# Step sizes and sample edges of a state-space mixer, computed with one operand in PSUM

## The edit

The three earlier tokens (`conv_s`) are copied by ScalarE into bank 0 of `mp`, and the edges accumulate in bank 1 of it. Most intermediate rows of the step sizes lie in banks 0 to 3 of `mp` instead of `dts`. Two VectorE copies bring the step size and its running sum back to `dts`, ScalarE takes the Exp of the running sum twice, and the two memsets of `one_cum` move from the middle of the step sizes to behind the edges.

```diff
--- before.py
+++ after.py
@@ -279,7 +279,7 @@
 
 def ssd_steps(engine):
 
-    out = {"P": ["tok"], "V": ["x", "u", "dt", "small", "tok", (0, "cumd")], "A": ["e", "ln", "exps", "negated"]}[engine]
+    out = {"P": ["tok"], "V": ["edges", "x", "u", "dt", "small", "tok", (0, "cumd")], "A": ["edges", "e", "ln", "exps", "negated"]}[engine]
     for tb in range(3):
         if engine == "P":
             out += [(tb, "tr"), (tb, "cum", 0), (tb, "cum", 1), (tb, "y", 0), (tb, "cum", 2), (tb, "y", 1), (tb, "cum", 3),
@@ -1746,6 +1746,8 @@
                 for c in range(AHEAD):
                     weights(0, RING, b + AHEAD + c)
                 need(hn_v, ("rw", "done"))
+                arrived(act_, layer, "conv_here")
+                A_.mark(f(mp[:, 0, 0:CB * NS * 3], conv_s.rearrange("p a b c -> p (a b c)"), ACT.Copy), ss["A"], "edges")
                 act_.wait_ge(rw_saved, 1)
 
                 def silus(c):
@@ -1759,7 +1761,7 @@
                     act_.wait_ge(chunk_done, b + c + 1)
                     here = gp[:, (b + c) % RING]
                     if c == 0:
-                        f(dts[0:16, 1], here[0:16, 0:T], ACT.Identity, bias=PR("dt_bias", 0, 16)).then_inc(psum_free, 1)
+                        f(mp[0:16, 3, 0:T], here[0:16, 0:T], ACT.Identity, bias=PR("dt_bias", 0, 16)).then_inc(psum_free, 1)
                     else:
                         i = c - 1
                         if i >= 4:
@@ -1770,14 +1772,15 @@
                                 cv_first, i)
                     if c == 1:
                         need(V, "x")
-                        f(dts[0:16, 4], dts[0:16, 3], ACT.Exp, scale=-1.0)
+                        f(mp[0:16, 1, 0:T], mp[0:16, 2, 0:T], ACT.Exp, scale=-1.0)
                         A_.mark(f(dts[0:16, 9, 0:1], PR("a_log", 0, 16), ACT.Exp), A, "e")
                     if c == 2:
                         need(V, "u")
-                        A_.mark(f(dts[0:16, 6], dts[0:16, 5], ACT.Ln), A, "ln")
+                        A_.mark(f(dts[0:16, 6], mp[0:16, 2, 0:T], ACT.Ln), A, "ln")
                     if c == 6:
                         need(V, "dt")
-                        f(dts[0:16, TOKQ[3]], dts[0:16, TOKQ[3]], ACT.Exp)
+                        f(mp[0:16, 2, 0:T], dts[0:16, TOKQ[3]], ACT.Exp)
+                        f(mp[0:16, 0, 0:T], dts[0:16, TOKQ[0]], ACT.Exp)
                         A_.mark(f(dts[0:16, TOKQ[2]], dts[0:16, TOKQ[0]], ACT.Exp), A, "exps")
                     silus(c)
                 first_weights("fill_ssd")
@@ -2245,53 +2248,57 @@
             def edges():
 
                 w = lambda j, n: each(each(par[:, PF["conv_w"][0] + j * CB:PF["conv_w"][0] + (j + 1) * CB], NS), n)
-                V_(tt(edge, conv_s, w(0, 3), ALU.mult))
-                V_(tt(edge_part, conv_s[:, :, :, 1:3], w(1, 2), ALU.mult))
-                V_(tt(edge[:, :, :, 0:2], edge[:, :, :, 0:2], edge_part, ALU.add))
-                V_(tt(edge_part[:, :, :, 0:1], conv_s[:, :, :, 2:3], w(2, 1), ALU.mult))
-                V_(tt(edge[:, :, :, 0:1], edge[:, :, :, 0:1], edge_part[:, :, :, 0:1], ALU.add))
+                old, acc = (split(mp[:, k, 0:CB * NS * 3], CB, NS, 3) for k in (0, 1))
+                need(ss["A"], "edges")
+                dve.wait_ge(rw_saved, 1)
+                V_(tt(acc, old, w(0, 3), ALU.mult))
+                V_(tt(edge_part, old[:, :, :, 1:3], w(1, 2), ALU.mult))
+                V_(tt(acc[:, :, :, 0:2], acc[:, :, :, 0:2], edge_part, ALU.add))
+                V_(tt(edge_part[:, :, :, 0:1], old[:, :, :, 2:3], w(2, 1), ALU.mult))
+                V_(tt(acc[:, :, :, 0:1], acc[:, :, :, 0:1], edge_part[:, :, :, 0:1], ALU.add))
                 bias = par[:, PF["conv_b"][0]:PF["conv_b"][0] + CB]
-                V_(tt(edge, edge, each(each(bias, NS), 3), ALU.add))
+                V_.mark(tt(edge, acc, each(each(bias, NS), 3), ALU.add), ss["V"], "edges")
+                V_(nc.vector.memset(one_cum, 0.0))
+                V_(nc.vector.memset(one_cum[0:16], 1.0))
 
             def ssm_columns():
                 V, A = ss["V"], ss["A"]
                 D_ = lambda k: dts[0:16, k]
                 V_.restart()
-                arrived(dve, layer, "conv_here")
-                dve.wait_ge(rw_saved, 1)
                 edges()
                 dve.wait_ge(psum_free, RING + BASE["ssm"] + 1)
-                V_(ts(D_(2), D_(1), 0.0, None, ALU.max))
-                V_(ts(D_(3), D_(1), -1.0, None, ALU.mult))
-                V_.mark(tt(D_(3), D_(3), D_(1), ALU.max), V, "x")
+                x_, u_, v_, w_ = (mp[0:16, k, 0:T] for k in (3, 1, 2, 0))
+                V_(ts(D_(2), x_, 0.0, None, ALU.max))
+                V_(ts(D_(3), x_, -1.0, None, ALU.mult))
+                V_.mark(tt(v_, D_(3), x_, ALU.max), V, "x")
                 convolve(0)
                 need(A, "e")
-                V_.mark(ts(D_(5), D_(4), 1.0, None, ALU.add), V, "u")
+                V_.mark(ts(v_, u_, 1.0, None, ALU.add), V, "u")
                 convolve(1)
                 need(A, "ln")
-                V_(ts(D_(5), D_(5), 1.0, 1e-30, ALU.subtract, ALU.add))
-                V_(nc.vector.reciprocal(D_(5), D_(5)))
-                V_(stt(D_(6), D_(6), 1e-30, D_(5), ALU.add, ALU.mult))
-                V_(tt(D_(6), D_(6), D_(4), ALU.mult))
+                V_(ts(v_, v_, 1.0, 1e-30, ALU.subtract, ALU.add))
+                V_(nc.vector.reciprocal(v_, v_))
+                V_(stt(D_(6), D_(6), 1e-30, v_, ALU.add, ALU.mult))
+                V_(tt(v_, D_(6), u_, ALU.mult))
                 convolve(2)
-                V_(tt(D_(1), D_(6), D_(2), ALU.add))
-                V_(ts(D_(2), D_(1), dts[0:16, 9, 0:1], -1.0, ALU.mult, ALU.mult))
-                V_(nc.vector.tensor_tensor_scan(D_(0), K("reset128", 0, 16), D_(2), 0.0, ALU.mult, ALU.add))
-                cp, lp = (D_(k)[:, 0:TP].rearrange("p (c t) -> p c t", t=P) for k in (0, 7))
-                cs, ls = (D_(k)[:, TP:T].rearrange("p (c t) -> p c t", t=SL) for k in (0, 7))
-                V_(tt(lp, each(cp[:, :, P - 1], P), cp, ALU.subtract))
-                V_.mark(tt(ls, each(cs[:, :, SL - 1], SL), cs, ALU.subtract), V, "dt")
-                V_(nc.vector.memset(one_cum, 0.0))
-                V_(nc.vector.memset(one_cum[0:16], 1.0))
-                V_(copy(one_cum[32:48], D_(0)))
+                V_(tt(x_, D_(2), v_, ALU.add))
+                V_(copy(D_(1), x_))
+                V_(ts(w_, x_, dts[0:16, 9, 0:1], -1.0, ALU.mult, ALU.mult))
+                V_(nc.vector.tensor_tensor_scan(u_, K("reset128", 0, 16), w_, 0.0, ALU.mult, ALU.add))
+                V_(copy(D_(0), u_))
+                up, cp, lp = (v[:, 0:TP].rearrange("p (c t) -> p c t", t=P) for v in (u_, D_(0), D_(7)))
+                us, cs, ls = (v[:, TP:T].rearrange("p (c t) -> p c t", t=SL) for v in (u_, D_(0), D_(7)))
+                V_(tt(lp, each(up[:, :, P - 1], P), cp, ALU.subtract))
+                V_.mark(tt(ls, each(us[:, :, SL - 1], SL), cs, ALU.subtract), V, "dt")
+                V_(copy(one_cum[32:48], u_))
                 convolve(3)
                 convolve(4)
                 convolve(5)
                 need(A, "exps")
-                V_(tt(D_(7), D_(7), D_(1), ALU.mult))
+                V_(tt(D_(7), v_, D_(1), ALU.mult))
                 id16 = K("ident", 0, 16)[:, 0:16]
-                V_(tt(dg[0:16, 0:2], each(D_(8)[:, P - 1:TP:P], 16), rep(id16, 2), ALU.mult))
-                V_.mark(tt(dg[0:16, 2:], each(D_(8)[:, TP + SL - 1:T:SL], 16), rep(id16, NS), ALU.mult), V, "small")
+                V_(tt(dg[0:16, 0:2], each(w_[:, P - 1:TP:P], 16), rep(id16, 2), ALU.mult))
+                V_.mark(tt(dg[0:16, 2:], each(w_[:, TP + SL - 1:T:SL], 16), rep(id16, NS), ALU.mult), V, "small")
                 for i in range(6, CB):
                     convolve(i)
```

## The program it belongs to

```python
full = jnp.concatenate([conv_s.astype(odt), xbc], axis=1)      # conv_s: 3 earlier tokens of each sample
xbc = sum(full[:, j:j + t] * cw[j] for j in range(CONV_W)) + p['ssm_conv_b'][l]
xbc = jax.nn.silu(xbc.astype(f32))
...
dt = jax.nn.softplus(dt_raw.astype(f32) + p['ssm_dt_bias'][l])
a = -jnp.exp(p['ssm_a_log'][l].astype(f32))
y, ssm_new = ssd_chunked(xs, dt, a, bm, cm, ssm_s.astype(f32))

# in ssd_chunked, for each chunk of 128 tokens
cum = jnp.cumsum(dtc * a, axis=1)
y = y + jnp.einsum('bign,bghpn->bighp', cc, state) * jnp.exp(cum)[..., None]
last = cum[:, -1]
wts = jnp.exp(last[:, None] - cum) * dtc
```

## The kernel as it stood

| what | value |
|---|---|
| median of 3 runs | 3109.57 us (3106.17 to 3111.55) |
| the profiled execution | 3115.79 us, span 3114.1 us |
| busy over the span | PE 91%, DVE 56%, ACT 40%, POOL 17% |
| 645 to 700 us (ssm, first layer) | PE busy 44.70, DVE 47.71, ACT 31.05, POOL 30.32 of 55 us; granted clock 0.97 |
| 2190 to 2245 us (ssm, second layer) | PE 47.39, DVE 47.13, ACT 32.00, POOL 29.07 of 55 us; clock 0.94 |
| L2250, 128x192, mean of 2 | 2458 ns |
| L2266, 16x320, mean of 2 | 482 ns |
| L2269 and L2272, 16x320 | 1514 and 1432 ns |
| L2273, reciprocal, 16x320 | 2142 ns |
| L2241, convolution, 128x255 from a gemm bank, mean of 48 | 482 ns |
| POOL L733 (`w_low`) | 5.05 us for two from 649.62 us, 2.41 us from 659.05 us |

### Profiler output for the unedited kernel

The page is one execution under the profiler, slowest core; times in us unless marked ns, Lnnn a source line. Parts: engine busy times, 40 slices in busy tenths (PEclk is TensorE's granted clock), DMA queues, the critical chain, the costliest instruction groups (busy, mean ns, idle before and its releaser), DMA issues. The chain is left out here.

```text
span 3114.1 us, 63966 instructions
## 1 busy us (share of the span) xinstructions
PE 2844.1 (91%) x25694; PEld 2645.1 (85%) x25694; DVE 1755.5 (56%) x2645; ACT 1253.0 (40%) x1739; POOL 521.4 (17%) x341
## 2 busy tenths in 40 slices
PE   7998989989988999899999988989898899998997
PEld 7998888777787898799889978987787788887997
DVE  4444764586576565544354458445756766655443
ACT  4534522254323443444254355222542234434542
POOL 0003650054400000000000046401543000000000
PEclk9999999999998999899999999999999989998998
DMA  4444340135374466344344443401454554663443
GB/s 164 148 148 140 118 141 18 37 115 181 109 278 162 158 211 220 129 149 148 116 152 148 149 134 112 126 24 34 138 176 144 224 213 128 221 222 119 149 148 105
DMA packets 119694, 448.21 MB, mean 144 GB/s; under 512 B 13648, under 2 KB 23920, under 8 KB 111664
## 3 DMA queue, kind: packets, MB, share of 16 engines
q1 hardware_dynamic: 97920, 329.78, 32.9%
q0 software_dynamic: 21552, 115.34, 10.1%
HBM read 397.04 MB, written 48.02 MB: 143 GB/s over the span
## 5 line engine op out<-in xcount | busy, mean ns | idle before, releaser
L1532 ACT ACTIVATE w_high<-ring 128x1024 fp32r<-128x1024 f32 x598 | 631.8, 1057 | 761.1 <-PE gemm_banks L902 320.9
L898 PE MATMUL gemm_banks<-in_high,w_high 128*128 128x320 f32 (+1 forms) x2720 | 802.3, 311 | 26.9 <-ACT w_high L1532 14.7
L1936 DVE TENSOR_TENSOR w_low<-ring,w_high 128x1024 fp32r<-128x1024 f32 x436 | 532.7, 1222 | 477.4 <-ACT w_high L1532 476.7
L899 PE MATMUL gemm_banks<-in_low,w_high 128*128 128x320 f32 (+1 forms) x2720 | 794.7, 308 | 0.0
L733 POOL TENSOR_TENSOR w_low<-ring,w_high 128x1024 fp32r<-128x1024 f32 x162 | 414.0, 2564 | 968.1 <-ACT w_high L1532 966.6
L898 PEld LDWEIGHTS gemm_banks<-in_high,w_high 128*128 128x128 f32 x2720 | 514.3, 189 | 33.8 <-issue 14.7
L899 PEld LDWEIGHTS gemm_banks<-in_low,w_high 128*128 128x128 f32 x2720 | 514.1, 189 | 1.7
L902 PE MATMUL gemm_banks<-in_high,w_low 128*128 128x320 f32 (+1 forms) x2720 | 451.0, 308 | 6.9 <-POOL w_low L733 3.9
L902 PEld LDWEIGHTS gemm_banks<-in_high,w_low 128*128 128x128 f32 x2720 | 408.8, 189 | 9.9 <-POOL w_low L733 5.1
L947 PE MATMUL gemm_banks<-in_high,w_high 128*128 128x320 f32 x640 | 209.2, 339 | 21.8 <-DVE arena L2062 16.7
L974 PE MATMUL gemm_banks<-act_high,w_high 128*128 128x320 f32 x704 | 208.3, 309 | 2.6 <-DVE arena L1985 2.6
(11 more groups left out here) (414 smaller groups left out, 4229.4 us busy)
## 6 DMA issues: line engine op xcount, KB each, us to landing
ring<-in_w SPq DMA_DIRECT2D x598, 512.0 KB, 3.6
arena<-in_kc POOLq DMA_DIRECT2D x14, 1024.0 KB, 6.6
arena<-in_vc POOLq DMA_DIRECT2D x14, 1024.0 KB, 7.3
out_fill<-stage SPq DMA_DIRECT2D x80, 160.0 KB, 4.0
arena<-in_ssm POOLq DMA_DIRECT2D x16, 512.0 KB, 13.6
out_s_ssm<-arena POOLq DMA_DIRECT2D x16, 512.0 KB, 14.0
arena<-in_ret POOLq DMA_DIRECT2D x16, 512.0 KB, 22.2
out_s_ret<-arena POOLq DMA_DIRECT2D x16, 512.0 KB, 7.1
```

The costliest lines, as they stand in the source:

```text
L898: mm(dst, w_high[:, slot, w(k)], in_high[:, k, 0:n], start=(k == 0), stop=False)
L899: mm(dst, w_high[:, slot, w(k)], in_low[:, k, 0:n], start=False, stop=False)
L1532: f(w_high[:, slot], ring[:, s, 0:D], ACT.Copy).then_inc(weights_high, 1)
L1936: tt(w_low[:, slot], ring[:, pos % RING, 0:D], w_high[:, slot].bitcast(F32), ALU.subtract).then_inc(weights_split, 1)
```

## Expected

VectorE was taken to bound the changed stretch; freed from GpSimd waits, it would gain 8.3 us per layer, 16.6 for two, about 12.5 after a quarter off: 3097 us, 8 in 10 between 3088 and 3108.

## Measured

New time over old: 0.9968, so close to no change.

Over 20 runs of each, the changed kernel takes 3105.86 us (median) and the kernel before 3115.81 us; the ratio is 0.9968, 95% interval 0.9956 to 0.9980. That is 10.0 us less (0.0032 x 3115.81), between 6.2 and 13.7 us. The profiled execution after has a span of 3096.1 us.

A forecast was written before the change was run, and what follows sets the result against it.

The forecast's parts named there:

- VectorE sets the pace in this stage: Where the change acts, 645 to 700 us: VectorE busy 47.7 of 55 us, TensorE 44.7, with TensorE waits of 11.4 us.
- Two edge operations gain 2.1 us each but start 2.4 us later: Edges, per layer: 2.1 us less each, input delayed about 2.4 us by a queued ScalarE copy; 1.8 us gained.
- The step sizes gain 7.2 us: Step sizes, per layer: L2269 and L2272 lose 1.05 us each, L2282 2.0, L2291 1.0, L2294 2.1; two copies cost 0.7.
- the sum: Edges and step sizes together: 8.3 us per layer, 16.6 us for two layers, reciprocal (2.14 us) assumed unchanged.
- A quarter of it comes back: Deduction from 16.6 us, leaving about 12.5: ScalarE table loads and Silus between steps, late mixer weights, a lower granted clock.
- The strongest way to the other side: Long VectorE operations: stretch goes with shapes, PSUM no cure; about 3 us per layer added, 3115 us; no separate chance given.

## Afterwards

### Why the prediction was right, and which terms were mis-sized

The kernel went from 3115.81 to 3105.86 us, ratio 0.9968 (0.9956 to 0.9980). The main cause of the gain: before the change, seven VectorE instructions a layer waited for a running GpSimd weight subtraction, because all their operands lay in SBUF; with an input in PSUM they no longer do. That they waited for GpSimd was shown by shortening only its subtractions in the otherwise unchanged kernel: a 192-element operation fell from 2.45 to 0.36 us, a 256-element one from 2.47 to 0.41, a 128-element one from 2.40 to 0.28, and the kernel took 3095.33 us where it had taken 3119.18 (ratio 0.9915). That PSUM frees them is seen in the changed kernel, where they take the same 0.36, 0.41 and 0.28 us beside a running subtraction of 2.4 us.

The Trainium skill states the conflict in "SBUF — State Buffer", section "Who interferes with whom": VectorE and GpSimd share a second port pair, a VectorE instruction with two SBUF inputs contends with a GpSimd instruction that reads SBUF, and the loser is held until the other ends. The trace agrees: the operations of 256, 320 and 128 elements (L2282, L2291, L2294) end 0.13 to 0.35 us behind the subtraction that they met. Two of the seven have a single input; they are taken up in the last section. The reciprocal, also with one SBUF input, kept 2.14 us with GpSimd at work (663.37 to 668.24 us) and with the subtractions cut short, and took 2.15 us in PSUM.

Below, the stage is the stretch from the multiplication with `rw_g` at the end of the RWKV branch to the mixer's first copy out of `mixer_banks`, once in each layer.

Step by step:

- **VectorE sets the pace in this stage.** Right. The stage shortened by 7.5 us in the first layer and 6.6 in the second, about as much as the durations on VectorE's queue give (7.3 and 6.5 us, worked out below), and all of TensorE's waits in it went from 17.1 to 10.3 us in the first layer.
- **Two edge operations gain 2.1 us each but start 2.4 us later.** Right: they gained 4.2 us together (2.45 to 0.36 and 2.45 to 0.37). In the first layer VectorE's idle time ahead of the edges grew from 2.9 to 5.2 us, in the second from 8.1 to 11.2, so the late start cost 2.3 and 3.1 us, in the second layer 0.7 more than the step had. With the edges alone in PSUM the two stages took 2.6 us less, with the step sizes alone 10.5 us less.
- **The step sizes gain 7.2 us (1.05 twice, 2.0, 1.0, 2.1) and pay 0.7 for two copies.** The gains measured 7.1 us (1.02, 0.95, 2.06, 1.00, 2.12). The price was mis-sized: a copy out of PSUM took 0.48 us and not 0.32, with its gap 0.52, so two cost 1.0 us; and four single-input forms that stay became slower once an operand lay in PSUM (twice 0.32 to 0.48, 0.37 to 0.55, 0.32 to 0.48), 0.7 us that the sum left out. 4.2 + 7.1 - 1.0 - 0.7 is 9.6 us; the stretch from the first edge operation to the mixer's first copy shortened by 9.7 us. Less the late start, 9.6 us is 7.3 and 6.5 us a layer, 13.8 us in all, where the sum had 16.6.
- **A quarter of it comes back through table loads, late weights and the clock.** The reason did not show, and that the amount came close was luck: the durations and the late start add up to 13.8 us over the two stages, and the stages shortened by 14.1 us, so nothing came back inside them. Of the 4.1 us that the quarter took off, 2.8 us made up for the prices missed above. TensorE's granted clock was no lower either: 0.95 and 0.95 in the two stages after, 0.95 and 0.94 before. The whole kernel gained 10.0 us (6.2 to 13.7), and the stages 14.1 us; the difference is no larger than the swing of the rest of the span in six profiles (2955.6 to 2967.5 us), and whether some of the gain is given back there was not settled. Much of the spread goes with the clock from one execution to the next: of the 20 of the changed kernel, the three with a granted clock of 0.953 took 3113.5 to 3118.4 us, the two with 0.960 and 0.961 took 3097.9 and 3098.3.
- **The strongest way to the other side: the lengths go with the shapes, and the change costs 3 us a layer.** Its premise is refuted by the shortened subtractions. Its price was too low: with GpSimd's subtractions of the segment cut short in both, the PSUM version's two stages are 8.9 us longer than the SBUF version's, about 4.5 us a layer.

The forecast was 12.5 us off 3109.6 us, 3097 us, with 0.77 for faster; 10.0 us off 3115.8 us came. The kernel before took 6 us more over 20 runs than over the first three, so the measured 3105.86 us lies only 2 us inside the upper end of the range (3108), although the gain was only 2.5 us less than forecast.

### What to carry to other kernels

Look for VectorE instructions that last much longer than others of their size, and lay GpSimd's timeline beside them: when the ends coincide, move one input to an idle PSUM bank, or shorten or move the GpSimd work. Count the price as well: a copy to get there (2.3 to 3.1 us of later start here, as it stood behind other ScalarE work) and single-input fp32 operations that go from 0.32 to 0.48 us for 320 elements. Where GpSimd has no such work, the same move costs time, 4.5 us a layer here.

### What was not expected of the hardware

Single-input VectorE operations of 320 fp32 elements took 0.32 us from SBUF to SBUF and 0.48 us as soon as the source lay in PSUM, in the copy as in the tensor-scalar forms. They also waited for GpSimd in SBUF (1.51 us for L2269, 0.32 with the short subtractions). The Trainium skill, "VectorE: DVE Perf Modes", section "Mode 2×_2P — use both read ports for one tensor", describes a mode of single-source operations that uses both SBUF read ports and needs its operands in SBUF. The trace agrees, with 0.32 us from SBUF and 0.48 us from PSUM. The wait for GpSimd fits as well, if one of these two ports is the one shared with GpSimd; no run here separates the ports.

A long addition ahead of the edges lost more than any one of them, 6.0 us, and the change left it: in the first layer the last 128x2560 operation of the RWKV branch took 8.85 us before and 8.86 after, in the second layer 2.83 us. In VectorE's timeline of the kernel before it is

```profile
637.75 8.85 DVE L2230 TENSOR_TENSOR arena<-arena 128x2560 f32<-128x2560 f32 x1
...
2182.37 2.83 DVE L2230 TENSOR_TENSOR arena<-arena 128x2560 f32<-128x2560 f32 x1
```

and in GpSimd's

```profile
638.31 5.59 POOL L733 TENSOR_TENSOR w_low<-ring,w_high 128x1024 fp32r<-128x1024 f32 x2
...
644.56 4.29 POOL L733 TENSOR_TENSOR w_low<-ring,w_high 128x1024 fp32r<-128x1024 f32 x1 [0.66 <-ACT w_high L1532]
```

The addition ends 2.70 us after the first two subtractions (646.60 against 643.90 us), and the third subtraction ends 2.25 us after the addition. That fits the two taking turns, VectorE first held by GpSimd and then holding it, although the profile starts the addition 0.56 us ahead of the subtractions. With the last of these subtractions cut short it took 6.51 us. That brought the edges no earlier: they started 17.6 us after the stage's start where they had started after 17.7, since VectorE sat idle behind the addition in both (5.2 and 2.9 us). So in this kernel the long addition did not hold the edges up. Moving it was not tried.
